# 24 of a convolution's 124 taps as diagonal products on TensorE, where nine were

## The diff under test

Tiles 1 to 3 have eight of their taps as diagonal products in place of three. The matrices (24 x 128 columns in place of 9 x 128, thus 1536 KB in place of 576 KB) no longer lie where the attention's weights are, but at the end of the arena, over memory that is used after them.

```diff
-PE_TAPS = (0, 3, 3, 3)
+PE_TAPS = (0, 8, 8, 8)
...
         s_exp = rg.take(2, 384)
         s_ln = rg.take(2, 384)
         s_sp = rg.take(2, 384)
+        s_taps = arena[:, 12256:12256 + P * sum(PE_TAPS)]
         s_w = rg.take(4, 384)
-        s_taps = s_w.rearrange("p a b -> p (a b)")[:, 0:P * sum(PE_TAPS)]
         s_sq = rg.take(CONV_TILES, TOKENS)
```

## The computation

```python
def even_mixer(h, w_in, w_out, dw_w, dw_b, ln_g, ln_b):
    proj = h @ w_in
    q, k, v, u, gate = jnp.split(
        proj, [SB_WIDTH, 2 * SB_WIDTH, 3 * SB_WIDTH, 3 * SB_WIDTH + CONV_CH], axis=-1)
    a_out = merge_heads(stick_breaking_attention(
        split_heads(q, SB_HEADS), split_heads(k, SB_HEADS), split_heads(v, SB_HEADS)))
    c = u * jax.nn.sigmoid(gate)
    c = causal_depthwise_conv(c, dw_w, dw_b)          # y_t = sum_k w_k x_{t-K+1+k} + b, K = 31
    c = jax.nn.silu(layer_norm(c, ln_g, ln_b))
    return jnp.concatenate([a_out.astype(h.dtype), c], axis=-1) @ w_out
```

## The kernel as it stood

| what | value |
|---|---|
| time, median of 3 | 1907.24 us |
| the profiled execution's own time | 1907.36 us |
| its span | 1905.5 us |
| TensorE (PE) busy | 1878.4 us, 99% |
| VectorE (DVE) busy | 1228.9 us, 64% |
| ScalarE (ACT) busy | 945.3 us, 50% |
| chain that ended last | PE 91%, DVE 3%, ACT 3% |
| load of the tap matrices (line 504) | 576 KB, issued at 908.7 us, landed in 5.7 us |
| hybrid stage, 1102.5 to 1204.0 us | PE busy 98.39, DVE 89.20, ACT 66.70 of 101.50 us |

### Its profile

One profiled execution on the slowest core, in us unless ns is written; L12 is line 12 of the kernel. 1 busy time (PEld: TensorE's weight loads), 2 busy tenths in 40 slices (PEclk: granted clock), 3 DMA queues, 4 the chain that ended last, 5 costly groups with the idle time before them and its releaser, 6 DMA issues.

```text
span 1905.5 us, 34294 instructions
## 1 busy us (share of the span) xinstructions
PE 1878.4 (99%) x13518; PEld 1748.3 (92%) x13518; DVE 1228.9 (64%) x1646; ACT 945.3 (50%) x1296; POOL 69.5 (4%) x98
## 2 busy tenths in 40 slices
PE   9999999999999999999999999999999999999998
PEld 8999999999998889999999998899999998889997
DVE  6666766675555647665766689666676665877665
ACT  5444544454446645444544458644454446455443
POOL 0000100000001000000100000100010001010000
PEclk9999999999999999999999999999999999999999
DMA  7555355545553145555555442565445453344552
GB/s 285 197 198 195 145 198 198 187 158 199 195 198 133 67 138 203 193 195 197 201 198 189 153 144 100 208 234 198 187 168 203 186 197 122 130 154 172 193 198 100
DMA packets 61361, 338.83 MB, mean 178 GB/s; under 512 B 6960, under 2 KB 7344, under 8 KB 32880
## 3 DMA queue, kind: packets, MB, share of 16 engines
q1 hardware_dynamic: 59328, 330.00, 46.9%
q0 software_dynamic: 1968, 7.93, 1.2%
HBM read 336.85 MB, written 1.05 MB: 177 GB/s over the span
## 4 chain that ended last, share of the span: by engine, by line
PE 91%; DVE 3%; ACT 3%; issue 1%; POOL 1%; DMA 1%; SPq 0%; DVEq 0%; ACTq 0%; POOLq 0%
PE X L1627 54%; PE Y L1627 36%; ACT hiA L570 1%; DVE xl L1107 1%; DMA rawA<-in_wa 1%; DVE loA L1075 1%; ACT arena L779 0%; DVE arena L1415 0%; PE X L1665 0%; ACT xh L616 0%; PE Y L2098 0%; PE X L1651 0%; DVE arena L1359 0%; POOL rstd L457 0%; DVE h L1154 0%
## 5 line engine op out<-in xcount | busy, mean ns | idle before, releaser
L1627 PE MATMUL X<-xh,hiA 128*128 128x256 f32 x2480 | 684.8, 278 | 1.6 <-DVE xl L1107 0.8
L1627 PE MATMUL X<-xl,hiA 128*128 128x256 f32 x2480 | 682.9, 277 | 0.0
L1627 PE MATMUL X<-xh,loA 128*128 128x256 f32 x2480 | 674.4, 277 | 0.0
L1075 DVE TENSOR_TENSOR loA<-rawA,hiA 128x2048 fp32r<-128x2048 f32 x219 | 501.8, 2291 | 265.5 <-ACT hiA L570 265.2
L1627 PEld LDWEIGHTS X<-xh,hiA 128*128 128x128 f32 x2480 | 465.9, 188 | 3.2 <-DVE loA L1061 1.6
L1627 PEld LDWEIGHTS X<-xl,hiA 128*128 128x128 f32 x2480 | 466.6, 188 | 0.0
L1627 PEld LDWEIGHTS X<-xh,loA 128*128 128x128 f32 x2480 | 460.5, 188 | 0.0
L570 ACT ACTIVATE hiA<-rawA 128x2048 fp32r<-128x2048 f32 (+1 forms) x235 | 423.4, 1802 | 49.4 <-PE Y L1627 30.1
L1627 PE MATMUL Y<-hiB,act_hh 128*128 128x512 f32 x704 | 275.7, 392 | 0.5 <-DVE act_hl L1221 0.5
L1627 PE MATMUL Y<-hiB,act_hl 128*128 128x512 f32 (+1 forms) x880 | 276.2, 347 | 0.0
L1627 PE MATMUL Y<-loB,act_hh 128*128 128x512 f32 x704 | 275.3, 391 | 0.0
(11 more groups left out here) (255 smaller groups left out, 2196.0 us busy)
## 6 DMA issues: line engine op xcount, KB each, us to landing
rawA<-in_wa SPq DMA_DIRECT2D x221, 1024.0 KB, 5.4
rawB<-in_wb SPq DMA_DIRECT2D x181, 512.0 KB, 3.5
row_gain<-in_rows POOLq DMA_DIRECT2D x8, 512.0 KB, 6.7
arena<-in_gla POOLq DMA_DIRECT2D x1, 1280.0 KB, 5.6
h<-in_x SPq DMA_DIRECT2D x2, 512.0 KB, 4.0
out<-h SPq DMA_DIRECT2D x2, 512.0 KB, 2.7
arena<-in_pool POOLq DMA_DIRECT2D x1, 768.0 KB, 5.5
arena<-in_taps POOLq DMA_DIRECT2D x1, 576.0 KB, 5.7
```

What stands on the lines that cost most here:

```text
L1075: nc.vector.tensor_tensor(loA[p][:, :], rawA[p][:, :], hiA[p][:, :].bitcast(f32), ALU.subtract).then_inc(a_lo, 1)
L1627: return say(nc.tensor.matmul(*args, **kw))
```

## On the chip

Change in run time: +0.23%.

The kernel with the change takes 1911.34 us (median of 18 runs, 1910.20 to 1912.97), the one before 1907.14 us in the same sessions (18 runs, 1905.88 to 1908.04). The ratio is 1.0023, with a 95% interval of 1.0016 to 1.0030: slower by 3 to 6 us. The forecast was 1912.0 us.

The account below looks back on a forecast made before the run. TensorE was taken to set the hybrid stage's pace; 6.4 us of added taps less gaps of 0.74, 0.78 and 0.15 us gave 4.8 us slower, 1912.0 us, with a range of 1910.2 to 1913.6.

Parts of the forecast that it names:

- A tap costs 0.43 us on TensorE: Hybrid stage, diagonal taps on TensorE: 0.43 us each, so 15 moved taps add 6.4 us there.
- The added taps fill TensorE's gap ahead of the one weight tile whose low part VectorE splits too late: Ahead of the block of weight tile a+5: added taps fill TensorE's idle 0.74 us.
- VectorE gains nothing while TensorE is behind: Up to the last softplus: splits shift with TensorE, VectorE's calls take the same numbers of taps, so no gain yet.
- VectorE's saving of 6.1 us wins no more than the two gaps at the end: Convolution's end: the saving removes only gaps of 0.78 us ahead of the output product and 0.15 us ahead of the means.
- The larger load adds at most tenths: Load of the tap matrices, some 190 us ahead of use: 960 KB more adds at most a few tenths of a us.
- The strongest way to the other side, VectorE's chain setting the end (1901 us): End of the hybrid stage: if VectorE's chain sets it, 6.1 us come off; faster by over 0.2% had chance 0.04.
- The sum, 4.8 us: Whole kernel: 6.4 - 0.74 - 0.78 - 0.15 = 4.8 us slower, 0.25%.

Follow-up runs that it names:

- the saving alone: The kernel before, with the 15 moved taps left out on VectorE and computed nowhere: 1905.53 us against 1907.36, ratio 0.9992.
- the cost alone: The changed kernel, with VectorE still doing all its 115 taps, so 15 are added twice: 1912.68 us against 1907.36 for the kernel before, ratio 1.0029.
- four taps for each tile: The changed kernel with four taps of each of tiles 1 to 3 on TensorE, 12 in all, in place of eight: 1908.07 us, one run.

## Review

### Why the prediction was right

The main cause: the change gives 15 products in float32, of 0.43 us each, to the engine that sets the pace of this stage, and takes their like from one that, where the relief arrives, does not. The cost is 6.4 us of TensorE; the kernel became 4.2 us slower (1907.14 to 1911.34 us, ratio 1.0023), since 1.1 us of the products fell where TensorE had stood idle, and VectorE's lighter work took away two waits of TensorE, 1.25 us together. The two halves were run apart: the added products alone, with VectorE's work as it was, cost 5.5 us, the taps left out on VectorE alone won 1.5 us; together that is 4.0 us.

- *A tap costs 0.43 us on TensorE.* Right: a group of eight takes 2.15 us more than one of three, 0.43 us a tap. The Trainium skill (FP8 and Floating Point Precision, section TensorE Precision Notes) says that true float32 goes through the array in four passes. The trace is in line with that: a product of the same 256 columns on split operands starts every 0.11 to 0.12 us (126 of them in 14.46 us), some 0.27 of it; that such a product goes through once is not shown.
- *The added taps fill TensorE's gap ahead of the one weight tile whose low part VectorE splits too late.* Right: the third group of taps pushed the block behind it by 1.07 us and not by 2.15. What the prediction did not say: up to there it was VectorE that set the pace in the kernel before. That block began 30.37 us after the stage's first product, 30.36 with the larger load alone and 30.23 with VectorE's taps left out, although TensorE's own work would have let it begin at 29.1 to 30.0 us. With the change it began at 35.55 us, and VectorE waited instead.
- *VectorE gains nothing while TensorE is behind.* Right: in the trace after it waits 5.7 us (0.44 before) for ScalarE, which waits for TensorE. With the added products alone, and VectorE's work unchanged, the kernel was 5.5 us slower (ratio 1.0029, 1.0018 to 1.0041), and the gaps at the convolution's end were 0.78 and 0.15 us, exactly as before.
- *VectorE's saving of 6.1 us wins no more than the two gaps at the end.* Right in kind: with the 15 taps left out on VectorE and done nowhere, the kernel was 1.5 us faster (ratio 0.9992, 0.9983 to 1.0001, so not clear of noise by its time), the stage 1.40 us shorter in the profile, 1.25 us of it at those two gaps, and VectorE idle for 4.62 us soon behind its last tap. The 4.8 us of taps that the chain of waits before showed at this place ran beside 4.5 us of TensorE's own products; a chain can pass through an engine that is hardly shorter than its neighbour.
- *The larger load adds at most tenths.* Right: loaded alone, with nine matrices used, it made no difference (ratio 1.0000, 0.9991 to 1.0009).
- *The strongest way to the other side, VectorE's chain setting the end (1901 us).* Excluded by the run without those taps: 6.1 us less would be 0.9968, outside its interval.
- *The sum, 4.8 us.* The measured 4.2 us, with an interval of 3 to 6, does not contradict it; the stage in the profiles, 3.99 us longer, says that it is a little high. (With 15 x 0.43 = 6.45 us for the taps the written sum gives 4.78.) The mis-sized terms are the gaps. The prediction took them from the idle time in the rows, 0.74 us ahead of a weight tile that VectorE had yet to split, 0.78 us ahead of the output product and 0.15 us ahead of the means over channels, 1.67 us in all. By the distance between starts they were 1.09 + 1.02 + 0.23 = 2.34 us. In the rows the products overlap: three taps are 1.46 us long, but what follows them without a wait starts after 1.11 us. So the row in front of a gap covers the first 0.35 us of the wait, and the idle time shown is what is left. The Trainium skill (Perfetto Trace Analysis, section Identifying the Most-Contended Engine) says that the busy share of matmuls is not a good measure of how close a kernel is to its limit, because pipelined instructions look smaller in the trace. Busy time misleads here too, but the other way about: the rows are longer than the distance between starts, and 0.74 us is shown where 1.09 us was lost. With the sizes by starts, 6.45 - 2.34 = 4.1 us, against 3.99 measured in the stage; what is left is less than the 0.19 us by which one block of 48 products, equal in both kernels, differs between the two profiles (5.84 us before, 5.65 us after). Had that block been as short before, the first gap would have been the longer for it: with the larger load alone it was 1.29 us.

### What to carry to other kernels

Moving work of equal price from a nearly full engine to the full one costs its price less the idle time that it happens to fill; count the relief of the other engine only up to the gaps that it causes, and look at the order of its work for where the relief arrives (here behind all other work of VectorE but the attention's last pairs, where TensorE waited for no more than 1.25 us of it). Where the rows of an engine overlap, as those of TensorE's products do here, measure a gap by the distance between starts against the same place without a wait, not by the idle time in the row. When two engines run neck and neck, run the saving alone and the cost alone: each says at once which of them pays.

### What the runs showed that was not expected

- The same 126 products at the beginning of the stage took 14.46 us until the first tap in three profiles (before, after, and the larger load alone) and 14.98 us in the other three (the saving alone, the cost alone, and four taps for each tile), at the same granted clock (1.00 in the stage); a block of 48 later took 5.65 or 5.84 us. No idle time shows between them. The cause stays open, and it was not tried; half a microsecond of any comparison of two single profiles here can be this, unless a wait takes it up, as TensorE's wait for VectorE's split does in the kernel before.
- Multiply-adds of VectorE on one tile in a row, each of which waits for the one ahead, took 0.51 us each (four in 2.04 us), but 0.41 us each when they alternate between tiles (eight in 3.25 us). The change has a trace of this: with tile 1 starting from its ninth tap, the last of the four taps ahead of the split that TensorE had waited for alternate, and the four take 1.79 us in place of 2.04. That the wait for the one ahead is the reason was not tested.
